# Last weighted sum and LayerNorm placed in the second layer's block, with residuals first and the norm on three engines

## The diff under test

`combine_last` and its block are removed. `last_sum` is a fourth part of the second layer's block, behind the experts on each engine. Its buffers lie in parts of the weight slots that the loop doesn't use. The loads of gain and bias are issued once the 15th pair's first product is done; the loads of the rows wait for the last scatter. TensorE adds the residuals of the four full tiles to eight banks before any row has landed. The tile of 32 rows is summed and normalised on VectorE alone, ahead of the others. For the full tiles VectorE forms the statistics and multiplies by the gain, ScalarE applies mean and root, GpSimd adds the bias of tiles 0 to 2 and VectorE that of tile 3, in halves.

```diff
-        combine_last(nc, S, 1)
+            layer_block(nc, odd_mixer(nc, S, W), *moe(nc, S, W), last_sum(nc, S, W))
...
+    BANKS = [(6, 7), (2, 3), (4, 5), (0, 1)]
...
+    def sync(sp):
+        sp.wait_ge(E.h_ps, PEELED)
+        sp.dma_start(g, S.d["ln_ffn_g"][1:2, :].to_broadcast([P, DM])).then_inc(ln_in, 16)
+        sp.dma_start(b, S.d["ln_ffn_b"][1:2, :].to_broadcast([P, DM])).then_inc(ln_in, 16)
+        sp.wait_ge(E.scattered, 1)
+        for t in (0, SAMPLE, 1, 2, 3):
+            sp.dma_start(y[0:ROWS[t], t, :, :], S.y_pairs[t * P:t * P + ROWS[t], :, :]).then_inc(y_in[t], 16)
+        sp.wait_ge(d_out, 1)
+        sp.dma_start(S.o["y_sample"][0, :, :], z[0:DEC, SAMPLE, :]).then_inc(stored, 16)
+        for t in range(3):
+            sp.wait_ge(g_out, t + 1)
+            sp.dma_start(S.o["y_prompt"][0, t * P:(t + 1) * P, :], z[:, t, :]).then_inc(stored, 16)
+        for h in range(2):
+            sp.wait_ge(d_out, h + 2)
+            sp.dma_start(S.o["y_prompt"][0, 3 * P:4 * P, h * HALF:(h + 1) * HALF], z[:, 3, h * HALF:(h + 1) * HALF]).then_inc(stored, 16)
+        sp.wait_ge(stored, 16 * 6)
...
+        pe.wait_ge(E.x_scaled, NT)
+        product(0, ident, x_tok[:, 0, :], True, False)
+        pe.wait_ge(E.y_sb, E.pe_end * 2)
+        product(1, ident, x_tok[:, 1, :], True, False)
+        product(2, ident, x_tok[:, 2, :], True, False)
+        pe.wait_ge(E.xT_sb, E.pe_end * 2 + 2)
+        product(3, ident, x_tok[:, 3, :], True, False)
+        for t in FULL:
+            pe.wait_ge(d_weight, t + 1)
+            pe.wait_ge(y_in[t], 16)
+            product(t, weight[:, 2 * t, :], y[:, t, 0, :], False, False)
+            product(t, weight[:, 2 * t + 1, :], y[:, t, 1, :], False, True).then_inc(p_sum, 1)
...
+        for t in FULL:
+            act.wait_ge(d_var, t + 2)
+            alink(root(t, P))
+            alink(A.activation(shift[:, t:t + 1], minus[:, t:t + 1], ACT.Identity, scale=rstd[:, t:t + 1]))
+            for h in range(2):
+                A.activation(z[:, t, h * HALF:(h + 1) * HALF], bank[BANKS[t][h]][:], ACT.Identity,
+                             bias=shift[:, t:t + 1], scale=rstd[:, t:t + 1]).then_inc(a_norm, 1)
...
+        def statistics(t, halves):
+            n = ROWS[t]
+            for h in range(2):
+                ins = V.bn_stats(st[0:n, t, 6 * h:6 * h + 6], halves[h])
+            link(ins)
+            link(V.bn_aggr(mv[0:n, t, :], st[0:n, t, :]))
+            V.tensor_scalar(minus[0:n, t:t + 1], mv[0:n, t, 0:1], -1.0, None, ALU.mult)
+            link(V.tensor_scalar(inverse[0:n, t:t + 1], mv[0:n, t, 1:2], EPS, None, ALU.add))
+            V.reciprocal(inverse[0:n, t:t + 1], inverse[0:n, t:t + 1]).then_inc(d_var, 1)
...
+        s, n = z[0:DEC, SAMPLE, :], DEC
+        dve.wait_ge(E.x_scaled, NT)
+        dve.wait_ge(y_in[SAMPLE], 16)
+        link(V.scalar_tensor_tensor(s, y[0:n, SAMPLE, 0, :], gates[0:n, SAMPLE, 0:1], x_tok[0:n, SAMPLE, :], ALU.mult, ALU.add))
+        link(V.scalar_tensor_tensor(s, y[0:n, SAMPLE, 1, :], gates[0:n, SAMPLE, 1:2], s, ALU.mult, ALU.add))
+        statistics(SAMPLE, [s[:, h * HALF:(h + 1) * HALF] for h in range(2)])
+        dve.wait_ge(ln_in, 32)
+        link(V.scalar_tensor_tensor(s, s, mv[0:n, SAMPLE, 0:1], g[0:n, :], ALU.subtract, ALU.mult))
+        dve.wait_ge(a_root, 1)
+        V.scalar_tensor_tensor(s, s, rstd[0:n, SAMPLE:], b[0:n, :], ALU.mult, ALU.add).then_inc(d_out, 1)
+        summed(0)
+        for t in range(1, NT - 1):
+            summed(t)
+            dve.wait_ge(a_norm, 2 * t)
+            V.tensor_tensor(z[:, t - 1, :], z[:, t - 1, :], g, ALU.mult).then_inc(d_gain, 1)
+        for h in range(2):
+            half = z[:, 3, h * HALF:(h + 1) * HALF]
+            dve.wait_ge(a_norm, 7 + h)
+            link(V.tensor_tensor(half, half, g[:, h * HALF:(h + 1) * HALF], ALU.mult))
+            V.tensor_tensor(half, half, b[:, h * HALF:(h + 1) * HALF], ALU.add).then_inc(d_out, 1)
+
+    def gpsimd(pool):
+        pool.wait_ge(ln_in, 32)
+        for t in range(3):
+            pool.wait_ge(d_gain, t + 1)
+            nc.gpsimd.tensor_tensor(z[:, t, :], z[:, t, :], b, ALU.add).then_inc(g_out, 1)
```

More of the change, by code:

```diff
@@ L1818, in moe @@
             going, g_cp, s_cp = es("going"), es("g_cp"), es("s_cp")
+            E = W.experts = State()
+            E.h_ps, E.y_sb, E.xT_sb, E.x_scaled, E.scattered = h_ps, y_sb, xT_sb, es("x_scaled"), es("scattered")
             def sync(sp):
@@ L1881, in gpsimd @@
                 pool.wait_ge(y_out[0], 16 * (PAIRS // 2))
+                pool.sem_inc(E.scattered, 1)
             def tensor(pe):
@@ L1933, in tensor @@
                     down_products(b)
-                end = pe.value_load(meta[0:1, MAXB:MAXB + 1], min_val=PAIRS, max_val=NPAIR)
+                end = E.pe_end = pe.value_load(meta[0:1, MAXB:MAXB + 1], min_val=PAIRS, max_val=NPAIR)
                 with pe.Fori(PEELED, end, 1) as b:
@@ L1968, in scalar @@
                     if b < NT:
-                        A.activation(x_tok[0:ROWS[b], b, :], x_tok[0:ROWS[b], b, :], ACT.Copy, scale=ALPHA)
+                        A.activation(x_tok[0:ROWS[b], b, :], x_tok[0:ROWS[b], b, :], ACT.Copy, scale=ALPHA).then_inc(E.x_scaled, 1)
                 end = act.value_load(meta[0:1, MAXB:MAXB + 1], min_val=PAIRS, max_val=NPAIR)
@@ L2005, in moe @@
             return routing, Part(sync, scalar, vector, gpsimd, tensor)
[L2008 to L2114, removed]
@@ L2117, in layer_block, with last_sum, tensor, product @@
-def layer_block(nc, W, mixer, routing, experts):
+def last_sum(nc, S, W):
+    bank, x_tok, ident, gates, E = S.bank, S.x_tok, S.ident("ident"), S.gates, W.experts
+    sem = W.named("c_")
+    FULL, SAMPLE = range(NT - 1), NT - 1
+    BANKS = [(6, 7), (2, 3), (4, 5), (0, 1)]
+    sb = Span(nc, "c_", MAP["first"] + W13, MAP["first"] + 3 * W13)
+    y = sb("y", [P, NT, 2, DM])
+    g, b = sb("ffn_g", [P, DM]), sb("ffn_b", [P, DM])
+    sb = Span(nc, "c_", MAP["second"], MAP["rest"])
+    z = sb("z", [P, NT, DM])
+    weight = sb("weight", [P, 2 * NT - 2, P])
+    st, mv = sb("st", [P, NT, 12]), sb("mv", [P, NT, 2])
+    spare = sb("spare", [P, 1])
+    inverse, minus, rstd, shift = (sb(x, [P, NT]) for x in ("inverse", "minus", "rstd", "shift"))
+    ln_in, d_weight, p_sum, d_var, a_root, a_norm, d_gain, g_out, d_out, stored = (
+        sem(x) for x in ("ln_in", "d_weight", "p_sum", "d_var", "a_root", "a_norm", "d_gain", "g_out", "d_out", "stored"))
+    y_in = [sem(f"y_in{t}") for t in range(NT)]
+    dch, ach = Chain(sem("d_chain")), Chain(sem("a_chain"))
+    def sync(sp):
[14 more added lines that the diff above has]
+        sp.wait_ge(stored, 16 * 6)
+    def tensor(pe):
+        T = nc.tensor
+        def product(t, left, right, start, stop):
+            for h in range(2):
+                mm = T.matmul(bank[BANKS[t][h]][:], left, right[:, h * HALF:(h + 1) * HALF], start=start, stop=stop)
+            return mm
+        pe.wait_ge(E.x_scaled, NT)
[10 more added lines that the diff above has]
+            product(t, weight[:, 2 * t + 1, :], y[:, t, 1, :], False, True).then_inc(p_sum, 1)
+    def scalar(act):
+        A = nc.scalar
+        def alink(ins):
+            act.wait_ge(ach.sem, ach.inc(ins))
+        def root(t, n):
+            return A.activation(rstd[0:n, t:t + 1], inverse[0:n, t:t + 1], ACT.Sqrt)
+        A.activation(spare, ident[:, 0:1], ACT.Sqrt)
+        act.wait_ge(d_var, 1)
+        root(SAMPLE, DEC).then_inc(a_root, 1)
+        for t in FULL:
[5 more added lines that the diff above has]
+                             bias=shift[:, t:t + 1], scale=rstd[:, t:t + 1]).then_inc(a_norm, 1)
+    def vector(dve):
+        V = nc.vector
+        def link(ins):
+            dve.wait_ge(dch.sem, dch.inc(ins))
+        for t in FULL:
+            for k in range(2):
+                ins = V.tensor_scalar(weight[:, 2 * t + k, :], ident, gates[:, t, k:k + 1], None, ALU.mult)
+            ins.then_inc(d_weight, 1)
+        def statistics(t, halves):
[7 more added lines that the diff above has]
+            V.reciprocal(inverse[0:n, t:t + 1], inverse[0:n, t:t + 1]).then_inc(d_var, 1)
+        def summed(t):
+            dve.wait_ge(p_sum, t + 1)
+            statistics(t, [bank[BANKS[t][h]][:] for h in range(2)])
+        s, n = z[0:DEC, SAMPLE, :], DEC
[13 more added lines that the diff above has]
+            V.tensor_tensor(z[:, t - 1, :], z[:, t - 1, :], g, ALU.mult).then_inc(d_gain, 1)
+        for h in range(2):
+            half = z[:, 3, h * HALF:(h + 1) * HALF]
[7 more added lines that the diff above has]
+            nc.gpsimd.tensor_tensor(z[:, t, :], z[:, t, :], b, ALU.add).then_inc(g_out, 1)
+    return Part(sync, scalar, vector, gpsimd, tensor)
@@ L2119, in layer_block @@
+def layer_block(nc, *parts):
     with nc.Block(no_gpsimd_drain=True) as block:
@@ L2121, in _ @@
         def _(sp):
-            mixer.sync(sp)
-            routing.sync(sp)
-            experts.sync(sp)
+            for part in parts:
```

(26 more changed lines are left out.)

## The computation

```python
gate = jax.nn.softmax(top_v, axis=-1) * g_prob[:, None]     # two gates for each token
...
y = grouped_experts(x, eid, gate, w1, w3, w2)               # sum over the two experts, gate * expert(x)
...
hp = layernorm(ALPHA * hp + hier_moe(hp, *mw), ln_ffn_g[layer], ln_ffn_b[layer])   # 512 tokens
hs = layernorm(ALPHA * hs + hier_moe(hs, *mw), ln_ffn_g[layer], ln_ffn_b[layer])   # 32 tokens

def layernorm(x, g, b):
    mu = jnp.mean(xf, -1, keepdims=True)
    var = jnp.mean(jnp.square(xf - mu), -1, keepdims=True)
    return ((xf - mu) * lax.rsqrt(var + LN_EPS) * g + b).astype(x.dtype)
```

## Baseline

| what | value |
|---|---|
| median of 3 runs | 1171.64 us (1169.56 to 1176.83) |
| profiled execution, its own time | 1169.13 us |
| its span in the trace | 1167.3 us |
| granted TensorE clock, mean | 0.937 |
| busy share: TensorE, VectorE, ScalarE, GpSimd | 87%, 33%, 19%, 10% |
| scatters of the last 77 us, issue to landing | 2.6 us (shortest), 14.6 us (longest) |
| one matrix-multiply instruction in `combine_last`, apart | 0.43 us |
| VectorE STT of 128x1 in the mixer's norm, mean | 0.16 us |

### Its profile

The page is one execution under the profiler, slowest core; times in us unless marked ns, Lnnn a source line. Parts: engine busy times, 40 slices in busy tenths (PEclk is TensorE's granted clock), DMA queues, the critical chain, the costliest instruction groups (busy, mean ns, idle before and its releaser), DMA issues. The chain is left out here.

```text
span 1167.3 us, 11907 instructions
## 1 busy us (share of the span) xinstructions
PE 1016.5 (87%) x4504; PEld 513.1 (44%) x4504; DVE 388.2 (33%) x1141; ACT 218.2 (19%) x523; POOL 120.8 (10%) x102
## 2 busy tenths in 40 slices
PE   6999999998999778887999779899889997787777
PEld 3355555457344223336455445554654432232322
DVE  0022225656112111114466454564731211111117
ACT  3022211120211001110333532221102111100100
POOL 0000000001111111112233220000011111011100
PEclk9999999997999989997999979998879999898988
DMA  9700007068899999949400029000849999999644
GB/s 326 274 1 1 1 7 293 1 222 333 319 419 419 419 420 421 419 173 321 161 4 3 4 95 374 27 19 19 331 159 403 420 419 420 422 420 414 246 164 170
DMA packets 66455, 276.70 MB, mean 237 GB/s; under 512 B 18930, under 2 KB 22995, under 8 KB 39968
## 3 DMA queue, kind: packets, MB, share of 16 engines
q1 hardware_dynamic: 50528, 252.99, 53.9%
q0 software_dynamic: 9856, 17.91, 4.1%
q10 hardware_dynamic: 6016, 5.06, 1.5%
HBM read 269.02 MB, written 24.72 MB: 252 GB/s over the span
## 5 line engine op out<-in xcount | busy, mean ns | idle before, releaser
L1894 PE MATMUL bank<-first,l_e_xT 128*64 128x512 f32 x1056 | 249.8, 628 | 51.6 <-DMA first<-in_expert_w 51.6
L1894 PEld LDWEIGHTS bank<-first,l_e_xT 128*64 128x64 f32 x1056 | 84.0, 145 | 213.0 <-issue 154.8
L1907 PE MATMUL bank<-second,l_e_hidT 128*64 128x512 f32 x528 | 122.2, 603 | 7.6 <-issue 7.1
L713 PE MATMUL bank<-m_w,m_xT 128*128 128x512 f32 x256 | 115.0, 605 | 1.5 <-ACT m_xp L523 1.5
L1980 DVE TENSOR_TENSOR l_e_hid<-l_e_sil,bank 128x256 f32<-128x256 f32 x33 | 13.9, 421 | 289.4 <-ACT l_e_sil L1957 289.4
L1209 PE MATMUL bank<-m_w,m_xT 128*128 128x512 f32 (+1 forms) x192 | 81.9, 582 | 7.8 <-ACT m_xT L971 7.8
L1957 ACT ACTIVATE l_e_sil<-bank 128x256 f32<-128x256 f32 x33 | 12.7, 383 | 376.7 <-PE bank L1894 376.7
L1989 DVE COPY l_e_y<-bank 128x512 f32<-128x512 f32 x66 | 45.6, 691 | 104.1 <-PE bank L1907 104.1
L713 PEld LDWEIGHTS bank<-m_w,m_xT 128*128 128x128 f32 x256 | 48.5, 194 | 59.5 <-issue 57.6
L1907 PEld LDWEIGHTS bank<-second,l_e_hidT 128*64 128x64 f32 x528 | 42.0, 138 | 65.1 <-issue 65.1
L1410 PE MATMUL bank<-m1a_wo,m1a_catP 128*128 128x512 f32 x128 | 60.5, 616 | 0.0
(11 more groups left out here) (338 smaller groups left out, 1103.9 us busy)
## 6 DMA issues: line engine op xcount, KB each, us to landing
first<-in_expert_w SPq DMA_DIRECT2D x132, 1024.0 KB, 23.7
second<-in_expert_w SPq DMA_DIRECT2D x66, 1024.0 KB, 24.7
m_w<-in_w_in_even SPq DMA_DIRECT2D x4, 2048.0 KB, 21.8
m_wo<-in_w_out_even SPq DMA_DIRECT2D x1, 4096.0 KB, 27.9
x_rows<-x_tok SPq DMA_DIRECT2D x8, 512.0 KB, 3.5
m_w<-in_w_in_odd SPq DMA_DIRECT2D x2, 2048.0 KB, 21.4
m1a_wo<-in_w_out_odd SPq DMA_DIRECT2D x1, 4096.0 KB, 13.0
c_y<-y_rows SPq DMA_DIRECT2D x4, 1024.0 KB, 10.4
```

The lines of the kernel that those rows point to most:

```text
L713: mm = T.matmul(bank[c % 2][0:n, :], xT[:, k, t * P:t * P + n], w[c][:, k, :], start=(k == 0), stop=(k == KT - 1))
L1894: mm = T.matmul(UP_PS[SLOTS * c:SLOTS * (c + 1), :], xT[:, k, SLOTS * c:SLOTS * (c + 1)], W.w13(pair, c)[:, :, k, :], start=(k == 0), stop ...
L1907: mm = T.matmul(Y_PS[h][SLOTS * c:SLOTS * (c + 1), :], hidT[:, f, SLOTS * c:SLOTS * (c + 1)], W.w2(pair, c)[:, f, h * HALF:(h + 1) * HALF] ...
```

## Expected

The prediction took VectorE to become the limit of the last 38 us in TensorE's place. It counted 7.0 and 1.2, 8.2 us saved, put 2 us on GpSimd's additions and forecast 6.5 us less, 1165.0 us, range 1159 to 1171.

## Measured

Run time went down by 0.8%.

| | before | after |
|---|---|---|
| median of 12 runs | 1172.08 us (1168.55 to 1181.01) | 1163.01 us (1159.18 to 1171.97) |
| ratio after to before | | 0.992, 95% interval 0.9895 to 0.9944 |
| profiled execution: own time, span | 1169.13, 1167.3 us | 1161.59, 1159.8 us |
| last scatter issued, to the end of the span | 42.2 us | 37.5 us |

The kernel is 9.4 us faster (0.8%), with an interval of 6.6 to 12.3 us; both are the ratio's, taken on 1172.08 us, and the two medians differ by 9.1 us. The two profiles differ by 7.5 us: 4.6 lie behind the issue of the last scatter, 2.9 ahead of it, where both kernels do the same work.

What follows compares the result with a forecast made beforehand.

Steps and rivals of the forecast that it cites:

- VectorE would become the limit: Behind the rows' load, TensorE is done after 18.7 us against 30.2, VectorE's chain takes 27.5, the last store leaves at 27.8.
- The meeting of the engines, 1.2 us: Between the blocks: without the clearing and meeting, the rows' load goes out near 1127.9, 1.2 us earlier.
- GpSimd's additions cost about 2 us: In the new norm: three GpSimd additions run beside statistics whose 128x1 operations on VectorE may slow; 2 us given back.
- The sum, 6.5 us: Whole kernel: 7.0 and 1.2 make 8.2 us saved, 2 us put on GpSimd's additions; forecast 6.5 us less, 1165.
- The feared case: Last stretch: additions hold VectorE 7 us in all, TensorE at half clock ends 13.8 us later, overtaking VectorE; about 1174.

## Review

### Why the prediction was right, and which terms were off

**The main cause.** The kernel is faster because TensorE no longer sums five tiles with their residuals, one after the other, while nothing else can end the kernel. From the first rows on it took 25.3 and 28.1 us in two profiles before, and 15.5 after. The rows' load also goes out 1.1 us earlier. VectorE took over as the limit: it ended 4.5 us behind TensorE's last sum before the change and 9.8 after it, which takes 5.2 us back, and a later landing of the rows and a longer end took another 1.0. So the stretch from the last scatter's issue to the end of the span fell from 42.2 and 45.1 us to 37.5.

What single parts are worth is known less well. With the residuals of tiles 1 to 3 back in line the stretch took 41.8 us, and of its extra 4.3 us some 2, by an estimate, are a slow clock on the first rows. With the old sum and norm inside the merged block it took 44.4 us (time unchanged). With the new sum and norm in a block of its own it took 42.6 us (time 0.2% shorter than before, not clear of noise). That last run also had gain and bias loaded in front of the rows, so it doesn't show that the merged block is needed: with the rows loaded first such a block would take about 38 to 39 us, an estimate from the parts measured, which no run tested.

**VectorE would become the limit: right.** The prediction put the small tile's landing 5.6 us behind the load's issue, then 21.9 us of VectorE's own work, 2 us for GpSimd, and 3.7 us to the end. Measured were 6.6, 21.3, 2.7 and 4.1. The largest error of these is 1.0 us, the landing of the small tile, taken from a neighbour's row of before.

**The meeting of the engines, 1.2 us: right.** The load followed the scatter by 2.9 instead of 4.0 us. (The prediction took 2.6 us for a scatter's landing; that holds for the last scatter before the change. The 14.6 us given with it as the longest scatter are the landing of the small tile's rows; the longest scatter of the last 77 us took 8.2.)

**GpSimd's additions cost about 2 us: the size was near (2.7), the place was wrong.** With the additions left out, VectorE's part took 21.3 us instead of 24.0. The prediction expected the small operations of the statistics to be held, from operations of 128x1 that took 630 ns beside GpSimd in the mixer. But the 630 ns are the mean of twelve, of which eight took 0.16 us. The slow ones looked like this, in the profile before:

```profile
579.93 2.35 POOL L1178 TENSOR_TENSOR x_tok<-x_tok,m_ffn_g 128x1024 f32<-128x1024 f32 x1
...
581.24 1.06 DVE L313 SCALAR_TENSOR_TENSOR m_frs<-m_ftmp,m_frs 128x1 f32<-128x1 f32 x1
582.33 0.27 DVE L309 TENSOR_SCALAR m_ftmp<-m_frs,m_fhalf 128x1 f32<-128x1 f32 x1
582.36 2.35 POOL L1180 TENSOR_TENSOR x_tok<-x_tok,m_ffn_b 128x1024 f32<-128x1024 f32 x1
582.64 2.09 DVE L313 SCALAR_TENSOR_TENSOR m_frs<-m_ftmp,m_frs 128x1 f32<-128x1 f32 x1
```

Each slow one reads two SBUF tensors and ends with GpSimd's running operation (582.30 beside 582.28, 584.73 beside 584.71); the tensor_scalar beside them keeps its 0.27 us. So these rows had shown already which operations are held. In the new norm the statistics weren't held at all (1.28 us beside an addition and without one; the 128x1 operations stayed at 0.14 to 0.16). Held were the operations that read two SBUF tensors: the multiplications by the gain, 1.77 and 1.69 instead of 1.21 us, and the first addition of the last tile, 2.71 instead of 0.69. Each was issued while GpSimd was adding and took the rest of GpSimd's addition and then its own length, less 0.12 to 0.15 us. It goes the other way round too: GpSimd's third addition was issued 0.16 us behind a VectorE multiplication of 0.68 us and took 2.72 us instead of 2.33.

By the Trainium skill, page "SBUF — State Buffer", section "Who interferes with whom", a VectorE instruction with two SBUF inputs contends with a GpSimd instruction that reads SBUF. This case's traces agree, with 2.0 us for the addition that was issued 0.55 us behind GpSimd's. That the later of the two waits for the whole of the other, the page states for VectorE's two-port modes; these rows show it for two inputs.

**The sum, 6.5 us, was smaller than the measured 9.4 (6.6 to 12.3).** The terms give 6.2 (8.2 less 2). The measured time fell where the prediction said in part by luck, since two errors went opposite ways. Against the very profile that the prediction counted from, the stretch shrank by 4.6 us only, 1.6 less than the terms, through the late small tile, the additions and the end. The other error is the length of the old stretch, for which one profile was taken: there the granted clock was 1.00 for all of TensorE's sums. In a second execution of the same kernel TensorE had 0.66 of full speed around the first rows and 0.64 around the small tile, the 8 instructions took 5.45 and 5.54 us instead of 3.6, and the stretch 45.1 us instead of 42.2. After the change TensorE has slow rows as well (its 32 instructions took 15.49 us, where the same ones at a granted clock of 1.00 took 14.34 in the block of its own), but VectorE needs the first sum only at 1138.69, 8.2 us after TensorE begins it, so the slow clock is hidden. The feared case, with TensorE at half clock overtaking VectorE, didn't come: it ran at 0.50 for the first 3.1 us of its sums and at 0.99 to 1.00 from there to its last.

**What stays open.** 4.6 and 7.6 us of the 9.4 are seen in the changed stretch, against the two profiles of before. The rest is 1.8 or 4.8 us. Noise can make the first, as 7.6 us lies inside the interval; 4.6 lies outside it. The part ahead of the last scatter ended at 1125.1 and 1127.5 us in two executions before, and anywhere between 1119.5 and 1130.4 in six of the changed kernel and of the experiments. No run here separates a steady difference from this spread. Why the granted clock was low for some rows and not for others stays open too.

### What to carry to other kernels

At the end of a kernel, ask what each engine can do before the last data land: the residuals, the gain and bias loads and the meeting of the engines cost nothing once they lie in front of that wait, and behind it each cost between 1 and 5 us. Then add up the next engine's chain before counting the first one's gain: here TensorE gave up 9.8 us against one profile and 12.6 against the other, and VectorE's longer chain behind it took back 5.2. When work goes from VectorE to GpSimd, look at what VectorE does meanwhile: beside operations with one input (statistics read from PSUM, tensor_scalar of 128x1) the helper was free, and beside operations with two SBUF tensors it cost 2.7 us and saved 3.4. And before a mean goes into a sum, look at the single operations behind it.

### What the runs showed of the hardware

- A float32 product of 8 instructions on TensorE took 3.59 to 3.67 us or 5.39 to 5.59 us in the same place of the same sum, as the mean granted clock was 1.00 or about 0.65 (so 1.2 GHz for part of the time). The first rows were summed after 1.10 us of idle at full clock in one execution, and after 1.25 us of idle partly at half clock in another. In two of three executions of the old sum the clock fell for the small tile, after 22.6 and 22.7 us in which TensorE had been busy without a gap.
- A VectorE operation with two SBUF inputs that was issued while GpSimd worked on SBUF tensors took the rest of GpSimd's operation and then its own length, less about 0.13 us: 1.77, 1.69 and 2.71 us instead of 1.21, 1.21 and 0.69 after the change, and 2.68 instead of 0.69 with the residuals in line. GpSimd's addition behind such an operation took 2.72 us instead of 2.33. VectorE's operations with one input kept their times beside GpSimd.
- VectorE's new part took 23.98 us in two executions, one of them in a block of its own: it repeated to the hundredth, while the landing of the small tile moved between 6.59 and 7.54 us in four executions with the same five loads.
- The time to the last scatter varied by 11 us among eight executions with the same work in it; 4.7 us of it were there by the first layer's large products, which began at 22.2, 23.9, 25.1 and 26.9 us in four of them; up to there the mean granted clock was 1.00, 0.93, 0.86 and 0.81.
